# Top-k rounds, paired state additions and the spread of the state steps in the mixer of a hybrid encoder step

**Profiler page.** One profiled execution on the slowest core, in us unless ns is written; L12 is line 12 of the kernel. 1 busy time (PEld: TensorE's weight loads), 2 busy tenths in 40 slices (PEclk: granted clock), 3 DMA queues, 4 the chain that ended last, 5 costly groups with the idle time before them and its releaser, 6 DMA issues. The chain is left out here.

```text
span 1347.8 us, 22926 instructions
## 1 busy us (share of the span) xinstructions
PE 1265.1 (94%) x9011; PEld 1177.5 (87%) x9011; DVE 720.4 (53%) x1080; ACT 351.0 (26%) x537; POOL 432.7 (32%) x203
## 2 busy tenths in 40 slices
PE   6899999999999979999978988979999999999995
PEld 1599999999999967988766666969999999999995
DVE  3688988988552285765854433683323323222114
ACT  3421212212111143544522332233122122211111
POOL 0234434433433423322231100323333433334432
PEclk9899999999999979999975875989999999999998
DMA  9245454444442224111200001111222222222222
GB/s 380 99 157 170 157 171 158 169 158 140 137 149 84 81 94 149 64 63 63 70 1 0 2 5 36 63 62 63 80 91 78 78 83 88 74 75 81 82 83 83
DMA packets 39158, 132.12 MB, mean 98 GB/s; under 512 B 4724, under 2 KB 5892, under 8 KB 37700
## 3 DMA queue, kind: packets, MB, share of 16 engines
q1 hardware_dynamic: 39108, 131.43, 29.4%
HBM read 128.05 MB, written 3.36 MB: 97 GB/s over the span
## 5 line engine op out<-in xcount | busy, mean ns | idle before, releaser
L404 POOL TENSOR_TENSOR w_lo<-raw,w_hi 128x1024 fp32r<-128x1024 f32 (+2 forms) x182 | 406.8, 2235 | 813.4 <-ACT w_hi L483 813.4
L483 ACT ACTIVATE w_hi<-raw 128x1024 fp32r<-128x1024 f32 (+2 forms) x182 | 175.9, 967 | 758.1 <-PE acc L802 682.5
L802 PE MATMUL acc<-h_hi,w_hi 128*128 128x288 f32 x1472 | 315.2, 296 | 0.7 <-POOL w_lo L404 0.7
L802 PE MATMUL acc<-h_hi,w_lo 128*128 128x288 f32 x1472 | 315.3, 296 | 0.0
L802 PE MATMUL acc<-h_lo,w_hi 128*128 128x288 f32 x1472 | 315.1, 296 | 0.0
L802 PEld LDWEIGHTS acc<-h_hi,w_hi 128*128 128x128 f32 x1472 | 237.3, 189 | 0.9 <-issue 0.9
L802 PEld LDWEIGHTS acc<-h_lo,w_hi 128*128 128x128 f32 x1472 | 237.3, 189 | 0.0
L802 PEld LDWEIGHTS acc<-h_hi,w_lo 128*128 128x128 f32 x1472 | 237.3, 189 | 0.0
L1314 DVE CUSTOM_DVE_ANT_0 aux<-ada,cond_all 128x1024 f32<-128x1024 f32 x112 | 186.7, 1667 | 20.0 <-DMA ada<-w_ada_rows_in 14.1
L802 PE MATMUL acc<-g_lo,w_hi 128*128 128x288 f32 x704 | 150.8, 296 | 0.0
L802 PE MATMUL acc<-g_hi,w_hi 128*128 128x288 f32 x704 | 150.7, 296 | 0.0
(11 more groups left out here) (196 smaller groups left out, 1221.0 us busy)
## 6 DMA issues: line engine op xcount, KB each, us to landing
ada<-w_ada_rows_in SPq DMA_DIRECT2D x56, 512.0 KB, 3.4
raw<-w_gate_in SPq DMA_DIRECT2D x44, 512.0 KB, 3.4
raw<-w_up_in SPq DMA_DIRECT2D x44, 512.0 KB, 3.3
raw<-w_down_in SPq DMA_DIRECT2D x32, 384.0 KB, 3.1
raw<-w_in_in SPq DMA_DIRECT2D x22, 512.0 KB, 3.3
raw<-w_down_in SPq DMA_DIRECT2D x32, 320.0 KB, 2.9
ada_units<-w_ada_units_in SPq DMA_DIRECT2D x8, 1024.0 KB, 16.6
raw<-w_out_in SPq DMA_DIRECT2D x8, 512.0 KB, 3.4
```

What stands on the lines that cost most here:

```text
L404: pool.tensor_tensor(w_lo[:, slot, 0:nk, :], raw[:, slot, 0:nk, :], w_hi[:, slot, 0:nk, :].bitcast(F32), ALU.subtract).then_inc(split, 1)
L483: act.activation(w_hi[:, slot, 0:nk, :], raw[:, slot, 0:nk, :], ACT.Copy).then_inc(rounded, 1)
L802: ins = pe.matmul(acc[:, 2 * b + half, 0:HALF], w[:, slot, n, :], a[:, k, HALF * half:HALF * (half + 1)], start=first and n == 0 and m == ...
```

**Starting point.**

| | us |
|---|---|
| median of three runs | 1349.43 (1344.73 to 1349.64) |
| profiled execution | 1349.59, span 1347.8, mean granted TensorE clock 0.942 |
| PE busy over the span | 1265.1 (94%) |
| DVE / ACT / POOL busy | 720.4 / 351.0 / 432.7 |
| last matmul of the w_in units starts | 685.83 |
| first matmul of the w_out product starts | 839.80 |

**Task.**

```
x = x + 0.5*gate1*SwiGLU1(mod(RMSNorm(x)))
z = mod(RMSNorm(x)) @ w_in                     # 22 units of 128 columns
A: gated linear attention, 4 heads, dk 64, dv 128, blocks of 16 tokens:
     o = q_dec @ S + causal(q_dec @ k_dec^T) @ v     (per block)
     S = S * exp(tot) + k_end^T @ v                  (per block, in order)
B: sparse attention, 8 query heads, 2 kv heads: an indexer's score per (query, key);
     the top k = 128 (prompt) or 80 (sample) keys of each query are kept;
     softmax(q k^T / 8 - slope*dist) v over the kept keys
x = x + gate2*(concat(A, B) @ w_out)
x = RMSNorm(x + 0.5*gate3*SwiGLU2(mod(RMSNorm(x))))
```

**Change tried.** Three things. All 48 + 10 top-k rounds are issued beside the pairs of the w_in units. Two consecutive blocks' additions are issued together at even steps, for one wait and one semaphore, and go to bank 1 or bank 3 in turn. The state steps are laid out five beside each of the pairs 12 to 19. For bank 1 to be free, v and k of the next tile are both turned through bank 0, one after the other (`turn_values` at b = 3, `turn_keys` at b = 4, each copied by ACT before the next), the even and the odd heads' scores follow one another in bank 0 (with a wait of PE on its own matmuls, `attn_even`), and the sums of squares use bank 0. The `turn(21)`, `weigh(10)` and `turn(22)` that stood in unit 21 stand behind the units.

```diff
 def gla_steps(p):
-    first = 10 + 5 * min(p - BESIDE_Z - 1, 2) + 4 * max(p - BESIDE_Z - 3, 0)
-    if p == BESIDE_Z:
-        return list(range(10))
-    return list(range(first, first + (5 if p < BESIDE_Z + 3 else 4))) if p < PAIRS else []
+    return list(range(5 * (p - BESIDE_Z), 5 * (p - BESIDE_Z) + 5)) if p < PAIRS else []
+def addition_place(n):
+    return acc[:, 1 + n // 2 % 2 * 2, 2 * P * (n % 2):2 * P * (n % 2 + 1)]
...
 # PE, ACT: beside the units
-                if p == BESIDE_Z:
-                    ... turn(2 * p - 3) / weigh(p - 2), turn(2 * p - 2)
...
 # PE
-            def addition(n):
+            def additions(n):
-                pe.wait_ge(block_ready, 2 * i + b // 4 + 1)
-                if n:
-                    pe.wait_ge(s_ready, n)
+                pe.wait_ge(block_ready, 2 * i + n % 8 // 4 + 1)
+                if n >= 4:
+                    pe.wait_ge(s_ready, n - 2)
+                for b in (n % 8, n % 8 + 1):
                     ... 4 matmuls into addition_place(b)
             def gla_addition(n):
-                if n < STEPS:
-                    addition(n)
+                if n < STEPS and n % 2 == 0:
+                    additions(n)
+            def turn_keys(i):
+                pe.wait_ge(v_kept, i + 1)
+                ... 2 transposes into acc[0:nt, 0, ...], then_inc(k_made, 1)
             def tile_scores(i):
+                for r in range(2):
+                    if r:
+                        pe.wait_ge(attn_even, i + 1)
                     ... heads r, r + 2, all into bank 0
+                if b == 4 and i < SAMPLE:
+                    turn_keys(i + 1)
             turn_values(0)
             for p in range(BESIDE_Z, PAIRS + 2):
                 if p == BESIDE_Z:
+                    pair_begun(p)
+                    turn_keys(0)
+                    pair_ended(p)
+                    tile_scores(0)
                     for n in steps_here: gla_addition(n); gla_step(n)
                 else:
-                    for q in range(4):
+                    for q in range(5):
...
 # DVE
                 if p < 6:
                     top_eight(1)
-                    top_eight(2 + p % 2)
+                    top_eight(2)
+                    top_eight(3)
-                if p == 7:
+                if p >= 7:
                     top_eight(2)
                     top_eight(3)
-                if p >= 8:
-                    top_eight(2 + p % 2)
-                    top_eight(3 - p % 2)
-                    top_eight(2 + p % 2)
+                    top_eight(2)
+                    top_eight(3)
+            selection(2)
             for p in range(BESIDE_Z, PAIRS + 1):
                 if p == BESIDE_Z:
-                    for n in steps_here[0:6]: gla_step(n); top_eight(2); top_eight(3)
-                    selection(2)
                     far_scores(2 * p)
                     far_scores(2 * p + 1)
-                    inverse_rows(...); the other four steps
+                for q in range(5): ... as for the other pairs, one step per q
+                if p == BESIDE_Z:
                     selection(3)
             def new_state(n):
-                vec.wait_ge(u_made, n + 1)
+                vec.wait_ge(u_made, n // 2 + 1)
-                ... acc[:, 3, P * j:P * j + P]
+                ... addition_place(n)[:, P * j:P * j + P]
```

More of the change, by code:

```diff
@@ L239, in program @@
         v_turned, v_ready = sem("v_turned"), sem("v_ready")
-        tok_made, tok_ready, block_ready, attn_made, attn_ready, u_made, s_ready, inter_made, o_ready, s_first = (
-            sem(n) for n in ("tok_made", "tok_ready", "block_ready", "attn_made", "attn_ready", "u_made",
+        v_made, v_kept, k_made, tok_ready, block_ready, attn_even, attn_made, attn_ready, u_made, s_ready, inter_made, o_ready, s_first = (
+            sem(n) for n in ("v_made", "v_kept", "k_made", "tok_ready", "block_ready", "attn_even", "attn_made", "attn_ready", "u_made",
                              "s_ready", "inter_made", "o_ready", "s_first"))
@@ L739, in gla_step @@
                     gla_out(i - 1)
+                if b == 3 and i < SAMPLE:
+                    kept_values(i + 1)
                 if b == 4 and i < SAMPLE:
-                    turned_tile(i + 1)
+                    kept_keys(i + 1)
                 if n == STEPS + 2:
@@ L769, in _ @@
                             pair_ended(p)
-                        for n in steps_here[q:q + 1] + (steps_here[4:5] if q == 3 else []):
+                        for n in steps_here[q:q + 1]:
                             gla_step(n)
@@ L1064, in between @@
                         pair_ended(p)
[L1065 to L1070, removed]
             for u in range(4, NZ):
@@ L1104, in tile_scores @@
                 pe.wait_ge(tok_ready, i + 1)
[L1105 to L1109, removed]
-            def addition(n):
-                i, b = n // 8, n % 8
-                _, nt, _, _ = TILES[i]
-                pe.wait_ge(block_ready, 2 * i + b // 4 + 1)
-                if n:
-                    pe.wait_ge(s_ready, n)
[L1118 to L1121, removed]
+                for r in range(2):
+                    if r:
+                        pe.wait_ge(attn_even, i + 1)
+                    rows = slice(GLA_DK * r, GLA_DK * r + GLA_DK)
+                    for h in (r, r + 2):
+                        ins = pe.matmul(acc[0:nt, 0, P * h:P * h + nt], k_dec[rows, h // 2, t0:t0 + nt],
+                                        z[rows, GQ + h // 2, t0:t0 + nt], start=True, stop=True)
+                    ins.then_inc(attn_made if r else attn_even, 1)
+            def additions(n):
+                i = n // 8
+                _, nt, _, _ = TILES[i]
+                pe.wait_ge(block_ready, 2 * i + n % 8 // 4 + 1)
+                if n >= 4:
+                    pe.wait_ge(s_ready, n - 2)
+                for b in (n % 8, n % 8 + 1):
+                    for h in range(GLA_HEADS):
+                        rows = slice(GLA_DK * (h % 2), GLA_DK * (h % 2) + GLA_DK)
+                        ins = pe.matmul(addition_place(b)[rows, P * (h // 2):P * (h // 2) + P],
+                                        k_block[0:nt, b, GLA_DK * h:GLA_DK * (h + 1)],
+                                        v_tok[0:nt, i % 2, P * h:P * h + P], start=True, stop=True)
                 ins.then_inc(u_made, 1)
@@ L1168, in tile_mean_square @@
                     pe.wait_ge(attn_ready, len(TILES))
-                sums_of = acc[0:4, 1, 2 * P:2 * P + nt] if i < SAMPLE else aux[0:4, 0, 0:nt]
+                    pe.wait_ge(gla_scaled, i)
+                sums_of = acc[0:4, 0, 0:nt] if i < SAMPLE else aux[0:4, 0, 0:nt]
                 for h in range(GLA_HEADS):
@@ L1207, in _ @@
             pe.wait_ge(z_ready, NZ + SPARE)
-            turn_tile(0)
-            tile_scores(0)
+            turn_values(0)
             for p in range(BESIDE_Z, PAIRS + 2):
@@ L1215, in _ @@
                         gla_step(n)
-                        if n == 6:
-                            pair_scores(p + 1)
                 else:
-                    for q in range(4):
+                    for q in range(5):
                         if q == 0:
@@ L1540, in tile_mask @@
                     vec.wait_ge(inter_made, 8 * (i - 1))
[L1541 to L1545, removed]
+                mask = c("causal", nt)[:, 0:nt].bitcast(I32).rearrange("p (o n) -> p o n", o=1).to_broadcast([nt, GLA_HEADS, nt])
+                vec.copy_predicated(attn[0:nt, i % 2, :, 0:nt], mask,
+                                    acc[0:nt, 0, :].rearrange("p (h n) -> p h n", h=4)[:, :, 0:nt]).then_inc(attn_ready, 1)
             def new_state(n):
@@ L1659, in _ @@
                 if p == BESIDE_Z:
[L1660 to L1663, removed]
-                    selection(2)
                     far_scores(2 * p)
                     far_scores(2 * p + 1)
-                    inverse_rows(p // PER_KV - 1)
-                    for n in steps_here[6:]:
+                for q in range(5):
+                    if q < 2 and BESIDE_Z < p < PAIRS:
+                        far_scores(2 * p + q)
+                    if q == 2 and p % PER_KV == 0:
+                        inverse_rows(p // PER_KV - 1)
+                    if q == 1 and p >= 14 and (p - 6) % PER_KV == 0:
+                        attended((p - 6) // PER_KV)
+                    for n in steps_here[q:q + 1]:
                         gla_step(n)
+                if p == BESIDE_Z:
                     selection(3)
[L1671 to L1680, removed]
             gla_inverse(SAMPLE)
```

41 lines of the change are left out of this document (22 added, 19 removed).

**Predicted.** Units bound first, then the mixer's tail: PE mostly at 1.2 GHz plus 24 us idle. 18 + 97.7 + 5.2 + 20 = 140.9 against 152, 11 less; clock 5.4; about 17 off 1349.6: 1332.5, range 1318 to 1345.

**Effect.** Change in run time: -3.1%.

The changed kernel takes 1306.9 us against 1347.5 before (medians of four runs each): a ratio of 0.969, 95% interval 0.964 to 0.974, 41 us less. The forecast was 1332.5, the range 1318 to 1345: right in sign, and too small by 26 us. The profiled execution took 1308.6 us, with a span of 1306.8 (before 1349.6 and 1347.8).

What follows compares the result with a forecast made beforehand.

Steps and rivals of the forecast that it cites:

- clock term: Pairs 13 to 19: high-clock share rises from 42% to 0.52, 129.3 / 1.40 = 92.3 us, 5.4 less.
- The units: w_in units: moved rounds make pair 12's scores about 1 us late; units end where they did within about 1 us.
- Pair 12: First pair behind the units: shrinks from 36 us to 18 us, still at the low clock.
- DVE's stretching of six steps: In pair 12: PE's steps no longer paced by DVE, 6 x (3.17 - 2.05) = 6.7 us goes.
- Pairs 13 to 19: PE's work grows from 86.2 to 97.7 us at the old clock mix; idle falls from 9.8 to 5.2 us.
- What trails: From 820 to 840 us: same pieces in the same order, unchanged at 20 us.
- Paired additions: State steps: no matmul and 18 waits removed, alone worth nothing, bounds -1.5 and +1.
- `attn_even`: PE's wait on its own matmuls, once per tile: 0.2 us, four times; bounds 0 and 0.8 us.
- B: Rival: clock holds nearly throughout, share 0.85, another 14 us off, 1318; chance 0.17.
- C: Rival: clock share drops to 0.30, 1346, or DVE slips beside the units and bank 0 copies cost, 1341; chance 0.22.
- D: Rival, pairs 12 to 19: clock never rises from 690 to 820, 22 us more, 1360; chance 0.05.
- E: Rival: PE never held by DVE, pair 12 shrinks only by its five steps, 9 us less gain, 1341; chance 0.06.

Runs made afterwards that it cites:

- experiment 1: The kernel before with only the top-k rounds moved beside the units: 1341.3 us, ratio 0.9945.
- experiments 6 and 7: The changed kernel run again, 1305.4 us (ratio 0.9666), and the changed kernel with the old seam behind the units, 1303.6 us (0.969).
- experiment 3: The changed kernel with the old layout of state steps (ten beside pair 12), additions still paired: 1318.5 us, ratio 0.9785.
- experiment 4: The changed kernel with both the old layout of state steps and unpaired additions: 1332.9 us, ratio 0.9899.
- experiment 5: The kernel before with 17 useless matmuls of 512 columns added beside pair 12: 1350.3 us, ratio 1.0013.
- experiments 8 to 10: The changed kernel with `attended` ahead of its pair's far scores, 1303.9 us; then also eight rounds earlier, 1301.6; then also ACT's copy before rounding in the last unit, 1299.7.
- experiment 10: The changed kernel with `attended` first, eight rounds earlier, and ACT's copy ahead of its rounding in the last unit: 1299.7 us, ratio 0.9633.

**Why the prediction was wrong.**

The step that failed is the clock term: pair 12 and the tail left at their old clock, and "a high share of 0.52" in between, together 5.4 us. The traces have 26.8 us less busy time of PE, some 24 of them by the clock. The idle time was forecast nearly right: 9.2 us in pair 12 and 4.6 behind it, 13.8 in all, where 16.2 went.

**The units: right.** Pair 12's scores came 64.3 us behind pair 0's, against 62.9 before: 1.4 us late where I had about 1. The units came out 0.2 us longer, with some 0.9 us of turn and weigh taken out. With these left in (experiment 1) the scores came 2.8 us late and the units ended 2.8 us late, so there was less room on DVE than I had counted. `selection(1)` also went as argued. Its first instruction took 2.29 us before, 1.07 us after, since it began 1.25 us later against a GpSimd instruction that ended 0.15 us before it in both traces; the trace agrees with the rule that the prediction cites from the Trainium skill, "SBUF — State Buffer", on the port pair:

```profile
646.40 1.07 DVE L1542 TENSOR_SCALAR score<-score 128x256 f32<-128x256 f32 x1
```

```profile
644.92 2.40 POOL L405 TENSOR_TENSOR w_lo<-raw,w_hi 128x1024 fp32r<-128x1024 f32 x1 [8.57 <-ACT w_hi L484]
```

**Pair 12: the step that failed first.** I priced it, "at the low clock", at 18 us. It took 10.9 at the high clock, and 15.3 in the second trace, where the clock was low for its first part. I had taken the low level behind the seam as given. What the runs show in its place is that with the new layout the clock stays up behind the seam, or is back within about 10 us (experiments 6 and 7). With ten steps in a row it went either way: up inside them when paired (experiment 3), down inside them when not (experiment 4), and low for all of 22 us at full occupancy with the rounds alone (experiment 1). What in the work lifts it is not shown.

One term of the 18 us was also too large. "DVE's stretching of six steps", 6.7 us, set DVE's 3.17 us per step against 2.05 of PE's. But `within` (1.9 us) and the two transposes (1.45 us) lay in these gaps too, so only about 3.4 us of them were idle: the waits for the state are 2.04, 0.22 and 1.04 us. Experiment 1 bears this out with 5.2 us for pair 12, where 6.7 + 2.5 had been summed. The other waits of pair 12, for POOL and for ACT's copies, went with the rest of the change: PE's idle time there fell from 9.5 to 0.6 us.

**Pairs 13 to 19: the size of the clock term.** "I take a high share of 0.52." The mean clock of 0.84 means 0.68. By my own formula that is 129.3 / 1.52 = 85 us of busy time where I had 92.3; measured is 79.5. Part of the rest is a slip in the sum: the 11.5 us for five steps and the tile's scores are low-clock times, and I added them to 86.2 us at the mix and then scaled both. In low-clock work it is 86.2 x 1.32 + 11.5 = 125.6, and 125.6 / 1.52 = 82.5. The last 3 us are about what the pairing saves (below). Idle is 4.5 us where I had 5.2. At pair 18 the wait is 1.51 us where I had 1.4.

**What trails: not nothing.** "From 820 to 840 nothing changes" was wrong by 6 us. PE waited 2.12 us there for the sample's squares. Before, the last from_state and the other sums stood ahead of a `turn`, and PE then waited while ACT and DVE made the squares. With five places per pair both stand behind the `turn` and cover that time, so the wait is gone (786.76 above, no idle before it). Both old-layout kernels have it, 2.12 us again. The rest is again the clock, 0.59 to 0.74.

**Paired additions: priced at 0.** Too low in both layouts: 4 us in the new one, near the scatter, and 14 in the old. They save time on PE even without a wait. Alone, an addition takes 0.59 us at the high clock to the start of the next group (760.82 to 761.41 in the earlier trace rows); two in a row take 1.03:

```profile
699.19 1.09 PE L1128 MATMUL acc<-v_tok,k_block 128*64 128x128 f32 x16
700.22 0.63 PE L1160 MATMUL acc<-q_half,state 128*128 128x32 f32 x4
```

That is 0.15 us less per pair of steps, 2.7 us for the 18, and about twice that at the low clock. In the old layout the two traces differ by 21.2 us between the first transposes and w_out: 5.4 are idle time, and 15.8 PE's busy time, which is mostly clock.

**`attn_even`: too cheap, and not the whole cost.** I put 0.2 us per tile, four times. `tile_scores` takes 0.71 us at the high clock before and 1.37 to 1.48 now, 0.65 to 0.77 more, and the sample's takes 0.5 more. The wait is the smaller half of it. Before, neighbouring heads stood on different halves of the rows, and their records began two at a time; now even heads follow even ones, and records begin one at a time. A whole `tile_scores`, and what of it had begun 0.02 us (before) and 0.10 us (now) after its start:

```profile
743.20 0.71 PE L1107 MATMUL acc<-z,k_dec 64*128 64x128 f32 x8
743.20 0.38 PE L1107 MATMUL acc<-z,k_dec 64*128 64x128 f32 x2
...
740.49 1.48 PE L1114 MATMUL acc<-z,k_dec 64*128 64x128 f32 x8
740.49 0.37 PE L1114 MATMUL acc<-z,k_dec 64*128 64x128 f32 x1
```

Records, or pairs of them, begin 0.11 us apart, only the second 0.22 us behind the first. Eight in a row instead of four pairs cost 4 x 0.11 = 0.44 us. The other 0.33 go to the wait: the second group begins at 741.26, 0.33 us behind the last record of the first (740.93), and its own second record comes 0.21 us later again.

**The rivals.** B (the clock holds) was the nearest, 1318 at a share of 0.85. The share was lower and the time lower still, since B left pair 12 and the tail at their forecast. C, D and E are out: the clock share rose, and PE in pair 12 was indeed held by DVE, but that is only 5.2 us. The prediction's sentence on the Trainium skill, "TensorE: Matmul & The Clock Gate", HAM oscillation, is borne out by half: the clock fell in idle time (718 in experiment 5), yet at 766.8 it fell without idle, and in experiment 1 steady occupancy did not bring it up.

What stays open: what in PE's work lifts and drops the clock; and how the 8 us between experiments 1 and 4 (the seam, the way through bank 0, pair 13's scores) divide. In the traces 2.6 of them are the units, 73.9 against 71.4 us. In the changed kernel the seam is worth nothing; in the old layout it was not tried alone.

**What to carry to other kernels.**

Where PE runs narrow work at the low clock, price a change by the level at which the stretch begins and by what lifts it again, and take both levels as separate cases for every stretch behind it; a mean of the two is the one value that no execution shows. Try not to lay all thin matmuls in one row: spread evenly over the pairs, the same work took 12 to 22 us less here, with no instruction removed, of which some 5 to 8 us were waits. Taking out single waits returned about what they took (experiments 8 to 10); the whole change took out 16 us of idle time and was worth 43. And when matmuls are put in another order, look whether two of them had run side by side.

**What the runs showed of the hardware.**

- The clock can stay low at full occupancy and fall without idle. PE was busy for 22.0 of 22 us at 0.50 (experiment 1), and 18.67 of 19 us at 1.00 right before a fall (experiment 10). In both stretches stood additions, from_state (32 columns, 0.27 us per matmul at the high clock), `within`, transposes and a pair's scores, in the second also the 64-row work of the sample tile. Which of these matters is not shown.
- One kernel's clock differs from execution to execution at one place: high from 690 to 747 in one trace of the changed kernel, low from 689 to 699 in the next, with times 0.1% apart.
- A matmul of 512 fp32 columns takes 0.98 us at the high clock with 128 rows of weights (fillers, 1.96 for two). The two score matmuls of a pair, on different halves of the rows, take 1.06 us together, because they run side by side: each is two records, and the records begin in twos, the first two within 0.02 us of each other.

```profile
727.86 0.70 PE L987 MATMUL aux<-z 64*128 64x512 f32 x2
728.39 0.60 PE L987 MATMUL aux<-z 64*128 64x512 f32 x2
```

- A wait of PE for its own matmuls between two groups of four records cost 0.33 us at the high clock (the `tile_scores` at 740.49 above); that its matmuls no longer ran two at a time cost another 0.44.
